# Order of the first transfers, and PSUM banks of the last tiles, in a two-layer encoder trunk

## The edit

GpSimd issues the load of W_CONV when tile 11 of x has landed, and waits for tiles 12 to 15 only before W_G. SyncE issues the spill of layer 0 only when W_G has landed. Tiles 8 to 15 of the result go through banks 4 to 7, then 0 to 3, in turn, so that a bank is used again four tiles later and not two; tiles 10 and 11 wait for the last reading of the FFN's banks.

```diff
+        def fin_bank(tile, hf):
+
+            return PS[4 + (tile % 2) * 2 + hf] if tile < 8 else PS[(4 + (tile % 4) * 2) % 8 + hf]
+
         def pe_fin(e, pair):
...
-                    bank = PS[4 + (tile % 2) * 2 + hf]
+                    bank = fin_bank(tile, hf)
...
-                    if tile >= 2:
-                        e.wait_ge(*ev("otw", tile - 2, hf))
+                    if 10 <= tile < 12:
+                        e.wait_ge(*ev("fact", DEPTH - 1, 87))
+                    elif tile >= 2:
+                        e.wait_ge(*ev("otw", tile - (2 if tile < 10 else 4), hf))
...
             if layer == 0:
+                e.wait_ge(*ev("xin", 11))
+            wload(e, w0 + W_CONV, [(wslot(w0 + W_CONV, KC * 256 * i, 256), wv[:, :, c:c + 256])
+                                   for i, c in enumerate((3328, 3584))])
+            if layer == 0:
                 for tile in range(12, 16):
                     e.wait_ge(*ev("xin", tile))
-            wload(e, w0 + W_CONV, [(wslot(w0 + W_CONV, KC * 256 * i, 256), wv[:, :, c:c + 256])
-                                   for i, c in enumerate((3328, 3584))])
             wload(e, w0 + W_G, [(wslot(w0 + W_G, 0, 512), wv[:, :, 2048:2560])])
...
             for layer in range(DEPTH):
+                if layer == 0:
+
+                    e.wait_ge(*ev("wload", W_G))
                 for blk in range(4):
                     e.wait_ge(*ev("hT", (layer, 0), blk))
                     e.dma_start(out=spill_d[layer][:, :, blkslice(blk)], in_=xT[:, 4:8, blkslice(blk)]).then_inc(
```

## The program it belongs to

```python
for l in range(DEPTH):                      # DEPTH = 2
    h = _rmsnorm(x, mix_norm_g[l])
    p = h @ w_in[l]                         # 1024 -> 3840
    hq, hff, hfb, hi, hg, nq, nk, nv, ca, cg = jnp.split(p, split_idx, axis=-1)
    y_hg = _hgrn2(hq, hff, hfb, hi, hg, lbs[l], hg_norm_g[l])       # gated linear recurrence, both directions
    y_na = _neighbourhood_attention(nq, nk, nv, na_rpb[l])          # 2-D window attention
    y_cv = _conformer_conv(ca, cg, conv_w[l], conv_b[l], ...)       # GLU, depthwise convolution of width 31
    mixed = jnp.concatenate([y_hg, y_na, y_cv], axis=-1)
    x = x + mixed @ w_out[l]
    h = _rmsnorm(x, ffn_norm_g[l])
    gt, up = jnp.split(h @ w_gate_up[l], 2, axis=-1)
    x = x + (jax.nn.silu(gt) * up) @ w_down[l]                      # FFN width 2816
return _rmsnorm(x, final_norm_g)

def _rmsnorm(x, g):
    return x * lax.rsqrt(jnp.mean(x * x, axis=-1, keepdims=True) + EPS) * g
```

## The kernel as it stood

| | us |
|---|---|
| median of 3 runs | 2078.93 (2078.59 to 2177.07) |
| profiled execution, its own time | 2073.57 |
| its span, slowest core (core 5) | 2072.0 |
| spans of cores 0 to 3 | 2066.3, 2049.1, 2052.9, 2070.6 |
| spans of cores 4 to 7 | 2055.7, 2072.0, 2068.1, 2053.0 |
| PE busy on core 5 | 1869.9 (90%) |
| a tile of x, from issue to landing (median) | 5.8 |

### Profiler output for the unedited kernel

One profiled execution on the slowest core, in us unless ns is written; L12 is line 12 of the kernel. 1 busy time (PEld: TensorE's weight loads), 2 busy tenths in 40 slices (PEclk: granted clock), 3 DMA queues, 4 the chain that ended last, 5 costly groups with the idle time before them and its releaser, 6 DMA issues.

```text
span 2072.0 us, 29980 instructions; the slowest of 8 cores (2049.1 to 2072.0 us)
## 1 busy us (share of the span) xinstructions
PE 1869.9 (90%) x9932; PEld 905.5 (44%) x9932; DVE 856.5 (41%) x1554; ACT 800.2 (39%) x1548; POOL 224.3 (11%) x244
## 2 busy tenths in 40 slices
PE   6799888688999999999999887868999999999996
PEld 4344444344444444444444444434444444444443
DVE  4313888466541111311131388866545111122213
ACT  5236888366321101211132777845633110023202
POOL 0000223100011101110000012320001110011100
PEclk9899999799999999999999988869999999999998
DMA  7633001302066665666553300121205657466762
GB/s 202 139 81 41 2 1 22 112 1 42 7 76 82 80 83 71 102 78 80 77 122 63 41 1 2 22 75 37 42 1 72 82 72 94 57 95 103 109 84 82
DMA packets 183525, 136.38 MB, mean 66 GB/s; under 512 B 4432, under 2 KB 168528, under 8 KB 183376
## 3 DMA queue, kind: packets, MB, share of 16 engines
q0 software_dynamic: 165952, 89.14, 33.8%
q1 hardware_dynamic: 17424, 45.32, 7.0%
HBM read 198.29 MB, written 16.78 MB: 104 GB/s over the span
## 4 chain that ended last, share of the span: by engine, by line
PE 74%; DVE 6%; issue 6%; DMA 6%; ACT 6%; SPq 1%; POOL 1%; DVEq 0%; ACTq 0%; POOLq 0%
PE ps L314 40%; PE ps L689 15%; PE ps L638 5%; PE ps L429 3%; DMA WB<-w_in 2%; PE ps L494 2%; DVE BIG L1291 2%; PE ps L393 1%; PE ps L495 1%; PE ps L479 1%; ACT BIG L920 1%; DMA WB<-w_gate_up 1%; PE ps L328 1%; SPq L1507 1%; PE ps L706 1%
## 5 line engine op out<-in xcount | busy, mean ns | idle before, releaser
L314 PE MATMUL ps<-hT,WB 128*128 128x512 bf16 x4480 | 1017.5, 388 | 44.9 <-DMA WB<-w_in 27.9
L314 PEld LDWEIGHTS ps<-hT,WB 128*128 128x128 bf16 x4480 | 440.8, 100 | 583.3 <-issue 94.1
L1009 ACT ACTIVATE BIG<-ps 128x512 f32<-128x512 f32 x176 | 104.6, 598 | 620.8 <-PE ps L314 620.7
L1356 DVE TENSOR_TENSOR BIG<-BIG,ps 128x512 bf16<-128x512 f32 x176 | 121.0, 688 | 457.8 <-PE ps L314 453.7
L689 PE MATMUL ps<-BIG,WB 128*128 128x512 bf16 x1408 | 304.5, 379 | 4.4 <-DVE BIG L1356 3.3
L689 PEld LDWEIGHTS ps<-BIG,WB 128*128 128x128 bf16 x1408 | 137.5, 98 | 171.5 <-issue 6.3
L1401 POOL DMA_DIRECT2D WB<-w_gate_up x88 | 76.9, 878 | 711.9 <-PE ps L314 453.9
L1372 DVE TENSOR_TENSOR xT<-xT,ps 128x512 f32<-128x512 f32 x64 | 44.0, 688 | 264.9 <-PE ps L689 264.9
L638 PE MATMUL ps<-BIG,WB 128*128 128x512 bf16 x512 | 115.2, 387 | 5.2 <-DVE BIG L1171 5.2
L726 ACT ACTIVATE BIG<-xT 128x512 bf16<-128x512 f32 x128 | 74.8, 625 | 113.7 <-DVE xT L1372 69.8
L1184 DVE SCALAR_TENSOR_TENSOR ps<-ps,BIG 128x512 f32<-128x512 f32 (+7 forms) x212 | 95.0, 485 | 17.5 <-PE ps L479 12.2
(11 more groups left out here) (120 smaller groups left out, 1693.1 us busy)
## 6 DMA issues: line engine op xcount, KB each, us to landing
WB<-w_gate_up POOLq DMA_DIRECT2D x88, 512.0 KB, 8.7
WB<-w_down POOLq DMA_DIRECT2D x16, 1408.0 KB, 11.8
WB<-w_in POOLq DMA_DIRECT2D x18, 512.0 KB, 7.6
BIG<-BIG SPq DMA_DIRECT2D x64, 129.8 KB, 2.5
BIG<-x SPq DMA_DIRECT2D x16, 512.0 KB, 5.8
spill<-xT SPq DMA_DIRECT2D x8, 1024.0 KB, 12.7
xT<-spill SPq DMA_DIRECT2D x8, 1024.0 KB, 13.9
out<-BIG SPq DMA_DIRECT2D x16, 512.0 KB, 2.9
```

The lines of the kernel that those rows point to most:

```text
L314: last = e.matmul(bank[0:n, :], wap[:, kc, c0:c0 + n], hT[:, kc, blkslice(blk)], start=kc == 0, stop=kc == KC - 1)
L1009: e.activation(out=SIL[gi % 2], in_=PS[(gi % 2) * 2][:], func=AF.Silu).then_inc(*tick("act_ffn", ("fsil", layer, gi)))
L1356: e.tensor_tensor(out=actT[:, j, b2 * 512:(b2 + 1) * 512], in0=SIL[gi % 2], in1=PS[(gi % 2) * 2 + 1][:], op=ALU.mult).then_inc(*tick("dve_ ...
```

## On the chip

New time over old: 0.9963, so close to no change.

The change made the kernel 8.8 us faster in the medians, 2079.32 to 2070.56 us (7 runs each); the ratio of the compared runs is 0.9963, 95% interval 0.9950 to 0.9975, that is 5 to 10 us. On another chip, measured later, it was 0.9945 (0.9923 to 0.9966).

What follows compares the result with a forecast made beforehand. TensorE was taken to fill the program except at its ends, bound by the slowest core's first weights and the tail's bank-freeing scaling. 2078.9 - 6.5 (start) - 4 (tail) = about 2068 us, range 2060 to 2077.

Steps and rivals of the forecast that it cites:

- 4 us for the tail: Among the last 64 transposes: of TensorE's 8.7 us waiting for the scaling that frees banks, 4 us come back.
- 6.5 for the start: On a late core the shifted copies move from 91.1 to about 81.5 plus 3 us, a gain of 6 to 7 us.
- the pace behind it: In the tail, two pairs of tiles in flight: ScalarE's squares (16 of 0.6 us), sums and roots set the pace.
- The mechanism of the start: First weights issued about ten microseconds earlier, spill out of their way; TensorE's 10.39 us wait on the slowest core was targeted.
- the last tile of x comes 3 us later: At the start, weights share DMA engines with x's last four tiles: 3 us delay, half of a tile's 5.8 us to landing.
- where 84.5 was forecast: Issue of the convolution's shifted copies on a late core: from 91.1 to about 81.5 plus 3 us of delay for x.
- didn't hold up the copies: Spill has some 20 us before the copies need its queue; the rival had it run into them, about 2083 us in all.
- this gain is carried to the end unchanged: From start to end of the program: the late core's 6.5 us was subtracted in full from 2078.9 us.
- The early core had been taken as not counting: At the start, early cores may lose 3 us, which the maximum over cores doesn't show.

Runs made afterwards that it cites:

- the start alone: Only the first weights beside the last tiles of x and the spill behind W_G, result's tiles through four banks as before; against the kernel before: 0.9988 (0.9965 to 1.0012).
- the two cut kernels: Whole change, and tail alone with old start, each with most later weight loads cut to a seventh or an eighth: slowest core 2037.0 and 2041.5 us, before 2076.2.

## Review

### Why the prediction was right in the time, and off in both terms

The forecast was 2068 us, 11 less than before, and 2070.56 was measured, 8.8 less and within the range of 2060 to 2077. That the sum came so near is partly luck: of its two terms, 4 us for the tail and 6.5 for the start, one was too small and the other too large.

- **The main cause of the gain is the tail.** Taking tiles 8 to 15 of the result through all eight PSUM banks and not four shortens the way from the last residual addition to the end of the span from 29.2 to 22.5 us, 6.7 us on the critical path, where nothing follows that could take it back; every core has it. The tail alone, with the start as before, was 0.9956 of before on each of two chips and 6.6 and 8.2 us less in the mean of the eight cores.
- **The tail was forecast at 4 us.** The step that failed is the pace behind it: with two pairs of tiles in flight, ScalarE's squares, sums and roots were to set it and to leave over half of TensorE's 8.7 us of waiting in place. The trace shows that VectorE's chain sets it: four scalings (2.73 us), two sums (0.22 us) and 0.7 us of waiting for the root, 3.55 us from pair to pair against 5.55 to 5.95 before. ScalarE's squares follow each other in about 0.58 us (2057.14, 2057.73, 2058.30, 2058.87), four in 2.4 us, and run during the scaling of the pair before (from 2056.98). TensorE's clock isn't the cause: on one core it was 0.69 of full speed in the tail, as before the change, and that core's tail took 22.5 us as well.
- **The mechanism of the start was right, and so was its size at the start.** First weights beside the last tiles of x, with the spill behind them, were to free the late cores. No core waits for its first weights (10.4 us on the slowest before), the last tile of x comes 3 us later (39.5 to 42.6 us on core 5), as was estimated, and the shifted copies go out at 83.3 us on that core, where 84.5 was forecast. Over three profiled executions with either start, the late core of a pair begins the convolution at 110.2 us with the old start and at 103.7 with the new one: the forecast 6.5 us. The mean of all cores gains 4.1. The spill had landed by 71.5 us and so didn't hold up the copies, though on two cores TensorE waits longer for them, 4.9 and 4.7 us after where it was 2.3 and 2.7.
- **The other step that failed is that this gain is carried to the end unchanged, 6.5 us on the slowest core.** Between the start and the end some of it is lost: the start alone took 1.3 us off the mean of the cores and 2.7 off the slowest, and added to the tail it brought 1.8 and 5.3 us. The two cores of a pair lag by 16 us at the end whatever the start: with the new start the lag is 3 to 5 us at the convolution and 14 to 16 at the last matmul of the FFN, with the old 6 to 11 and 17. The late core had been forecast to keep what it won; it wins it, and falls back again. The early core had been taken as not counting.
- **About half of the lag at the end comes with the traffic of the weights; that this traffic takes the start's gain is argued, not shown.** With the later loads cut to about a seventh the lag at the end was 8 to 10 us and not 16; with the new start it grew by 2 us behind the convolution and not by 9 to 13. But with the old start it grew by 5, where 5 to 11 were seen with all the weights, and with the loads cut 2.3 of the new start's 5.2 us in the mean of the cores were lost as well. The longest wait for weights behind the start is for the load of the attention's values, near 390 us, for which cores 4 and 5 of the kernel after wait 7.9 and 12.4 us:

```profile
387.67 5.86 PE L314 MATMUL ps<-hT,WB 128*128 128x512 bf16 x16 [7.93 <-DMA WB<-w_in]
```

```profile
395.51 6.50 PE L314 MATMUL ps<-hT,WB 128*128 128x512 bf16 x16 [12.36 <-DMA WB<-w_in]
```

Over the profiled executions that wait is 10.6 us in the mean of 24 cores with the new start and 9.5 with the old one, a difference of 1.1 us that is good to about 0.7. The Trainium skill says in HBM Reference, Specifications (TRN2), that the two cores of a domain share its bandwidth. The traces agree in that the lag shows within the pairs (0 and 1, 2 and 3, and so on) and shrinks with the traffic; no run here measured the shared bandwidth itself.

What stays open: how much of the start's gain reaches the slowest core (2.7 and 5.3 us, each uncertain by about 2), what makes the 8 to 10 us of lag that remain without the weights, and what takes the part of the start's gain that is lost: the two cut kernels differed by 4.5 us in the slowest core, in only four and two runs.

### What to carry to other kernels

Behind the last large stage a microsecond saved counts in full, as nothing follows it: with few PSUM banks in a chain of transpose, square, root and scaling, look for banks that the stage before has just left, so that the next tiles are in flight while the last engine of the chain works. A gain at the start of a long program on several cores has to be followed to the end, stage by stage and core by core; a core that was helped at the start can fall behind its neighbour again at later loads. Where the slowest core is drawn by chance, compare the mean of the cores too, and change one part at a time.

### What the runs showed of the hardware

- One core of each pair (0 and 1, 2 and 3, 4 and 5, 6 and 7) ends about 16 us behind the other in each kernel with full weights (averages of 15.3 to 16.7 us), whichever of them it is, and about 8 to 10 us with a seventh of the weight traffic.
- The same kernel before had average slowest spans of 2082.0, 2076.2 and 2082.0 us on three chips, a spread of 5.8 us, when the change's whole gain is 8.8.
- In the tail after, the eight cores had granted clocks from 0.69 to 0.84 of full speed and float32 transposes of 276 to 321 ns in the mean (0.67 to 0.75 and 349 to 367 ns before), and yet each took 22.5 to 22.6 us from the last residual addition to the end: TensorE didn't set the pace there.
- The last tile of x landed at 39.7 us in the mean of 24 cores with the old start and at 42.5 with the first weights beside it.
